# Attention key blocks shifted by 64, and the product with the gates on GpSimd

## What was changed

The key blocks of the bands start 64 keys earlier or later than the query blocks. A block of 128 queries then meets one block of 128 keys, from 64 before its first query to 64 after ("A" units, whole squares with two small corners zeroed), and two blocks of 64 keys, each with 64 queries: the keys from 64 to 127 of its own range with its later queries, and those from 128 to 65 before it with its earlier queries ("B" units for dilations 4 and 1 together, "b" for 16). LOW and HIGH are the partitions 0 to 63 and 64 to 127 of the scores. In the first half of the tokens dilation 16 stays as it was. The values are laid out to suit, with added loads for the edges; the masks follow; units are taken one at a time instead of in pairs, with shorter lags for the norms. The product with the gates goes from VectorE to GpSimd.

```diff
@@ units
-            for n in range(4 if b == 0 else 8):
-                units.append((s, "a", n, 0))
-            if b:
-                units.append((s, "p4", 4, 0))
-                units.append((s, "p1", 4, 0))
+            for n in H4:
+                if b:
+                    units.append((s, "b", n))
+                units.append((s, "a", n))
             for st in range(4 * b, 4 * b + 4):
-                for kind in ("d4", "d1"):
-                    for k in range(2):
-                        units.append((s, kind, st, k))
+                for kind in ("A4", "B", "A1"):
+                    units.append((s, kind, st))
...
+        def parts_of(g):
+            res = []
+            for i, (d, r, j) in enumerate(blocks_of(g)):
+                if halves(g):
+                    res.append((d, r, j, LOW, 64 * i, 1))
+                    if j:
+                        res.append((d, r, j, HIGH, 64 * i, 0))
+                elif d == 16 and j == 0:
+                    res.append((d, r, j, ALL, 128 * i, None))
+                else:
+                    res.append((d, r, j, ALL if j else HIGH, 128 * i, None))
             return res
...
-        ADD_LAG, SQ_LAG, SUM_LAG, Y_LAG = LAG, LAG + 2, LAG + 4, LAG + 6
+        ADD_LAG, SQ_LAG, SUM_LAG, Y_LAG = LAG, LAG + 2, LAG + 3, LAG + 5
@@ scores
-                for ks, qs, col, w in score_blocks(g):
+                for d, r, j, rows, col, half in parts_of(g):
+                    ks = keys(d, r, first_key(d, j, rows, half), rows.stop - rows.start)
+                    first, dims = queries(d, r, j, half)
+                    w = 128 if half is None else 64
                     for hh in range(2):
                         hp = slice(hh * 64, (hh + 1) * 64)
-                        ins = e.matmul(out=like(t[:, hh, col:col + w], qs[1]), lhsT=kTb[s % 2][hp, ks], rhs=query_ap(qTb[s % 2], hh * 64, *qs), start=True, stop=True)
+                        ins = e.matmul(out=like(t[rows, hh, col:col + w], dims), lhsT=kTb[s % 2][hp, ks], rhs=query_ap(qTb[s % 2], hh * 64, first, dims), start=True, stop=True)
@@ values
+                mine = parts_of(g)
+                if halves(g):
+                    now, then = [(g, p) for p in mine if p[3] is LOW], []
+                else:
+                    now, then = [(g, p) for p in mine if p[3] is ALL], [(g, p) for p in mine if p[3] is HIGH]
+                if g in half_unit:
+                    then += [(half_unit[g], p) for p in parts_of(half_unit[g]) if p[3] is HIGH]
+                elif kind == "A4" and not now:
+                    now, then = then, []
+                todo = now + then
+                if kind == "B" and n == 0:
+                    e.wait_ge(s_pv, g)
+                for i, (gp, (d, r, j, rows, col, half)) in enumerate(todo):
+                    if then and i == len(now):
+                        e.wait_ge(s_pv, half_unit[g] + 1)
+                    first, dims = sums(d, r, j, half)
+                    w = 128 if half is None else 64
                     for hh in range(2):
                         out = bass.AP(pO[G % 2], hh * 512 + first, [[1024, 128]] + dims)
-                        ins = e.matmul(out=out, lhsT=vb[:, hh * 64:hh * 64 + 128], rhs=like(prob(gp)[:, hh, col:col + w], dims), start=g in opens and n_ == 0, stop=g in closes and n_ + 1 == len(todo), skip_group_check=True)
+                        vb = value_tile(s, d, r, j, half)[rows, hh * 64:hh * 64 + 128]
+                        ins = e.matmul(out=out, lhsT=vb, rhs=like(prob[gp][rows, hh, col:col + w], dims), start=g in opens and i == 0, stop=g in closes and i + 1 == len(todo), skip_group_check=True)
@@ order on TensorE (ScalarE likewise)
-            for step in range(0, NSTEP, 2):
-                for g in pair(step):
-                    scores(g)
-                for g in (step - LAG, step - LAG + 1):
-                    if 0 <= g < NU and has_values(g):
-                        values(g)
-                    if g == step - LAG:
-                        for n in pair_sums_at(step, SUM_LAG):
-                            norm_sums(n)
+            for step in range(NSTEP):
+                if step < NU:
+                    scores(step)
+                if 0 <= step - LAG < NU:
+                    values(step - LAG)
+                for n in sums_at(step, SUM_LAG):
+                    norm_sums(n)
@@ masks on VectorE: units B and A1, one product of 1024 columns each; on GpSimd
+                if kind == "b":
...
+                    ins = e.tensor_tensor(out=t, in0=t, in1=mskB[:].rearrange("p h s q -> p h (s q)")[:, :, 0:256], op=ALU.mult)
+                else:
+                    t = prob[g][:].rearrange("p h (r q) -> p (h r) q", r=4)
+                    if kind == "a" and s < 4:
+                        ins = e.affine_select(out=t, in_=t, pattern=[[0, 8], [1, 128]], compare_op=ALU.is_ge, fill=0.0, base=0, channel_multiplier=-1)
+                    else:
+                        near, far = t[:, :, 0:64], t[:, :, 64:128]
+                        e.affine_select(out=near, in_=near, pattern=[[0, 8], [1, 64]], compare_op=ALU.is_ge, fill=0.0, base=64, channel_multiplier=-1)
+                        ins = e.affine_select(out=far, in_=far, pattern=[[0, 8], [-1, 64]], compare_op=ALU.is_ge, fill=0.0, base=0, channel_multiplier=1)
...
@@ GpSimd's order
+                for n in sums_at(step, Y_LAG):
+                    gate(n)
```

More of the change, by code:

```diff
@@ L63, in _const_table @@
     t = 4 * (q % 32) + q // 32
-    am = np.concatenate([(t >= k), (t <= k)], axis=1).astype(np.float32)
+    half = q[:, 0:64]
+    th = 4 * (half % 16) + half // 16
+    low = k < 64
+    am = np.concatenate([(k - 64 <= t) & (t <= k + 64)] + [np.where(low, k <= u, k - 64 >= u) for u in (half, th)], axis=1).astype(np.float32)
     c[:, C_AMASK:C_AMASK + 256] = am
@@ L84, in build @@
     qk_d = nc.dram_tensor("qk_scr", [8, 128, S], BF16, kind="Internal").ap()
-    v_d = nc.dram_tensor("v_scr", [S, 768], BF16, kind="Internal").ap()
+    v_t = nc.dram_tensor("v_scr", [S, 768], BF16, kind="Internal")
+    v_d = v_t.ap()
     sg_d = nc.dram_tensor("sg_scr", [4, 128, S], BF16, kind="Internal").ap()
@@ L202, in build @@
         AM = sb("AM", [128, 256], F32)
-        msk1 = sb("msk1", [128, 2, 4, 128], BF16)
+        mskA = sb("mskA", [128, 2, 4, 128], BF16)
+        mskB = sb("mskB", [128, 2, 8, 64], BF16)
         Pa = [sb(f"Pa{i}", [128, 2, 512], BF16) for i in range(5)]
[L205 to L208, removed]
+        PA4 = [sb(f"PA4_{i}", [128, 2, 512], BF16) for i in range(3)]
+        PB = [sb(f"PB_{i}", [128, 2, 512], BF16) for i in range(3)]
+        PA1 = [sb(f"PA1_{i}", [128, 2, 512], BF16) for i in range(3)]
         accF = [sb(f"accF{i}", [128, 2, 512], F32) for i in range(2)]
@@ L824, in act_p @@
                 values_a(st, 3)
+                if not more:
+                    e.dma_start(out=AM[:], in_=cst_d[:, C_AMASK:C_AMASK + 256]).then_inc(s_AM, 16)
                 norm(st, 2)
@@ L1146, in build @@
         NU = len(units)
-        at = {u: g for g, u in enumerate(units)}
         last_of = {u[0]: g for g, u in enumerate(units)}
-        last_a = {u[0]: g for g, u in enumerate(units) if u[1] == "a"}
+        last_a = {u[0]: g for g, u in enumerate(units) if u[1] in ("a", "b")}
         NSUM = 32
[L1152 to L1157, removed]
-            if d == 16:
[L1159 to L1164, removed]
+        LOW, HIGH, ALL = slice(0, 64), slice(64, 128), slice(0, 128)
@@ new lines, in keys, with queries @@
+        def keys(d, r, p0, count):
+            s0 = r + d * p0
+            return slice(s0, s0 + d * (count - 1) + 1, d)
+        def queries(d, r, j, half=None):
+            if d == 16:
+                return 128 * (r % 4) + r // 4 + (1024 * half if half else 0), [[512, 4 if half is None else 2], [4, 32]]
+            if d == 4:
+                return 512 * (j % 4) + 128 * r + (64 * half if half else 0), [[1, 128 if half is None else 64]]
+            return 512 * (j % 16 // 4) + 32 * (j % 4) + (16 * half if half else 0), [[128, 4], [1, 32 if half is None else 16]]
@@ L1166, in query_ap, with sums @@
+        def sums(d, r, j, half=None):
+            if d == 16:
+                return r // 4 + (256 * half if half else 0), [[128, 4 if half is None else 2], [4, 32]]
+            if d == 4:
+                return 128 * r + (64 * half if half else 0), [[1, 128 if half is None else 64]]
+            return 32 * (j % 4) + (16 * half if half else 0), [[128, 4], [1, 32 if half is None else 16]]
         def query_ap(t, half, first, dims):
@@ L1171, in like @@
                 return flat
[L1172 to L1182, removed]
-            b = s // 4
[L1184 to L1194, removed]
-            res = []
[L1196 to L1199, removed]
-            return res
@@ L1203, in cols_of @@
-        def cols_of(t, g):
[L1204 to L1217, removed]
@@ L1221, in pieces @@
[L1221 to L1252, removed]
```

(157 more changed lines are left out.)

89 lines of the change are left out of this document (26 added, 63 removed).

## The computation

```python
# per core: S = 4096 tokens, D = 1024, 8 attention heads of 64, window / dilation = 128 for each pattern
DILATED_PATTERNS = ((128, 1), (512, 4), (2048, 16))
hn = rmsnorm(x); proj = hn @ w_in                    # 1024 x 4096
aq, ak = partial_rotary(aq), partial_rotary(ak)
for window, d in DILATED_PATTERNS:                   # query t sees keys t, t-d, ..., t-window
    # on each of the d residue sequences: a causal band, 0 <= q - k <= 128
    scores = q @ k.T * 64 ** -0.5
    p = exp(where(band, scores, -inf) - max); o = p @ v; l = sum(p)
attn = sum(w_i * o_i) / sum(w_i * l_i)               # w_i = exp(max_i - max of all)
y_attn = head_rmsnorm(attn) * silu(ag)               # the product with the gates
y_hgrn = head_rmsnorm(hgrn2(hq, hf, hi)) * silu(hg)
out = final_rmsnorm(x + concat(y_attn, y_hgrn) @ w_out)
```

## The kernel as it stood

| what | before |
|---|---|
| time, median of 3 | 954.72 us (953.49 to 955.87) |
| profiled execution | 956.59 us, span of the slowest core 955.0 us |
| PE busy (matmuls) | 847.5 us, 89% (x5792) |
| ACT busy | 606.9 us, 64% |
| DVE busy | 594.1 us, 62% |
| POOL busy | 433.9 us, 45% |
| chain that ended last | PE 61%, DVE 11%, ACT 10%, issue 10%, DMA 5% |
| scores, L1471 | 936 matmuls, 82.4 us busy |
| values of d4 and d1, L1502 | 752 matmuls, 77.7 us busy |

### Its profile

How to read it: one execution, slowest core, us unless ns; L and a number is a source line. 1 busy time by engine, 2 the same in 40 slices (tenths; PEclk the granted TensorE clock), 3 DMA queues, 4 the chain that set the end, 5 groups by cost and what they waited for, 6 DMA issues and landing times.

```text
span 955.0 us, 20336 instructions; the slowest of 8 cores (942.9 to 955.0 us)
## 1 busy us (share of the span) xinstructions
PE 847.5 (89%) x5792; PEld 455.9 (48%) x5792; DVE 594.1 (62%) x888; ACT 606.9 (64%) x966; POOL 433.9 (45%) x474
## 2 busy tenths in 40 slices
PE   2888989999999999999999787887798888899996
PEld 1344445445444444454454444554465565544443
DVE  5366385475475464653752522888876777787766
ACT  3455457466466565674574456988889889854444
POOL 5252355455366147255452464564686676500000
PEclk9999999999999999999999897988999999999999
DMA  9995523415215125124122456567775863689996
GB/s 186 175 212 130 142 67 106 116 45 147 70 58 165 45 73 150 38 89 144 40 73 57 117 144 178 100 143 166 208 190 152 191 163 81 192 233 309 301 324 252
DMA packets 126874, 137.85 MB, mean 144 GB/s; under 512 B 67120, under 2 KB 108848, under 8 KB 126256
## 3 DMA queue, kind: packets, MB, share of 16 engines
q1 hardware_dynamic: 106528, 107.85, 39.0%
q0 software_dynamic: 10112, 12.58, 8.3%
q10 hardware_dynamic: 10128, 16.12, 6.3%
HBM read 104.55 MB, written 42.47 MB: 154 GB/s over the span
## 4 chain that ended last, share of the span: by engine, by line
PE 61%; DVE 11%; ACT 10%; issue 10%; DMA 5%; ACTq 1%; POOL 1%; DVEq 1%; SPq 0%; another core or an unknown queue 0%; POOLq 0%
PE pp L473 25%; PE pO L1502 7%; PE pp L471 6%; PE pc L1449 6%; PE pc L1451 6%; DMA W_ak<-w_in 5%; PE psc L1471 4%; ACT P L1532 4%; DVE CUM L912 3%; ACT Pa L1532 1%; PE ptr L497 1%; DVE accF L1596 1%; DVE Y1b L1607 1%; DVE P L1579 1%; ACT E L733 1%
## 5 line engine op out<-in xcount | busy, mean ns | idle before, releaser
L1532 ACT ACTIVATE P<-psc 128x1024 bf16<-128x1024 f32 (+2 forms) x128 | 114.8, 955 | 17.3 <-PE psc L1471 17.1
L1067 POOL TENSOR_TENSOR qdec<-QS,E 128x512 bf16<-128x512 f32 x32 | 46.1, 1440 | 142.8 <-ACT E L736 106.9
L1471 PE MATMUL psc<-qTb,kTb 64*128 64x128 bf16 (+1 forms) x936 | 82.4, 290 | 25.9 <-ACT P L1532 15.5
L1502 PE MATMUL pO<-P,V 128*128 128x128 bf16 (+1 forms) x752 | 77.7, 250 | 11.2 <-ACT LNRb L1547 4.5
L1059 POOL TENSOR_SCALAR stB<-stS,gt 128x128 bf16<-128x128 f32 x96 | 56.3, 601 | 64.4 <-DVE stS L966 64.4
L904 DVE CAST Vt<-pp 128x512 bf16<-128x512 f32 x32 | 21.4, 686 | 102.1 <-PE pp L471 101.7
L1653 POOL TENSOR_SCALAR_AFFINE_SELECT P<-P 128x512 bf16<-128x512 bf16 x64 | 54.8, 861 | 61.9 <-ACT P L1532 61.9
L1075 POOL TENSOR_TENSOR yh<-Y,SG 128x512 bf16<-128x512 f32 x32 | 50.2, 1598 | 64.0 <-ACT SG L668 64.0
L1471 PEld LDWEIGHTS psc<-qTb,kTb 64*128 64x128 bf16 x936 | 43.3, 125 | 56.3 <-issue 51.0
L1502 PEld LDWEIGHTS pO<-P,V 128*128 128x128 bf16 x752 | 54.5, 105 | 32.8 <-issue 29.4
L1449 PE MATMUL pc<-WO,yT 128*128 128x512 bf16 x256 | 65.7, 379 | 0.0
(11 more groups left out here) (154 smaller groups left out, 1910.4 us busy)
## 6 DMA issues: line engine op xcount, KB each, us to landing
zt<-x SPq DMA_DIRECT2D x32, 512.0 KB, 11.9
out<-zt SPq DMA_DIRECT2D x32, 512.0 KB, 11.8
xt<-x ACTq DMA_DIRECT2D x24, 512.0 KB, 6.2
V<-v_scr SPq DMA_DIRECT2D x14, 768.0 KB, 9.1
v_scr<-vst SPq DMA_DIRECT2D x32, 192.0 KB, 1.9
qk_scr<-qst SPq DMA_DIRECT2D x32, 128.0 KB, 2.4
qk_scr<-kst SPq DMA_DIRECT2D x32, 128.0 KB, 2.3
yh_scr<-yh SPq DMA_DIRECT2D x32, 128.0 KB, 5.3
```

The source lines that it names most:

```text
L1471: ins = e.matmul(out=like(t[:, hh, col:col + w], qs[1]), lhsT=kTb[s % 2][hp, ks], rhs=query_ap(qTb[s % 2], hh * 64, *qs), start=True, stop ...
L1502: ins = e.matmul(out=out, lhsT=vb[:, hh * 64:hh * 64 + 128], rhs=like(prob(gp)[:, hh, col:col + w], dims), start=g in opens and n_ == 0, s ...
L1532: e.activation(out=cols_of(prob(g)[:], g), in_=cols_of(psc[ring_of_unit[g] % 2][:], g), func=AF.Exp, scale=0.125).then_inc(s_exp, 1)
```

## Expected

The prediction took ScalarE's exponentials to set the attention's pace, TensorE close behind; of 36 us saved over eight stretches it kept half to two thirds, about 20 us, for a likeliest 935 us, range 917 to 958 us.

## On the chip

Slower: a run takes 3.8% more time than it did.

The changed kernel takes 991.1 and 992.2 us in its undisturbed runs, against 953.5 to 955.9 us before: ratio 1.0384, 95% interval 1.0356 to 1.0412. The prediction was 935 us (917 to 958).

A forecast was written before the change was run, and what follows sets the result against it.

The forecast's parts named there:

- ScalarE sets the pace, and 36 us of exponentials go: Attention part: ScalarE busiest, 45.85 and 44.88 of 50 us; exponentials save 3.0 us per early, 6.1 per late stretch, 36 us.
- VectorE, said to bound nothing: Attention part: VectorE gives up 32 products of 0.88 us, which neither bounds nor gains much.
- TensorE needs 24 us per early and 28 us per late stretch: Attention matmuls go from 2,112 to 4,016 at 30 to 40 ns per small one, filling TensorE as much as ScalarE.
- that same sum of TensorE's time: Attention stretches: TensorE needs about 24 us early and 28 us late, against ScalarE's 25.5 and 27.8 us with its norms.
- Half to two thirds of the gain stays after imperfect hand-overs: Attention part: two equally full engines, ScalarE and TensorE, hand over imperfectly, keeping about 20 of 36 us.
- The strongest way to the other side: Attention: each 64-column piece costs 60 ns, TensorE needs 31 and 39 us per stretch, kernel near 975 us; chance of slower 0.14.
- GpSimd has room for the gates: Attention part: 32 products of 0.88 us leave VectorE; even at twice that GpSimd, at 28.45 and 31.76 of 50 us, has room.

## Afterwards

### Why the prediction was wrong

The main cause of the slowdown is the granted clock of TensorE. The small pieces keep TensorE busy, but each works on half or a quarter of its array, and once the clock has fallen to its lower level, 1.2 GHz, they do not bring it back. From 585 to 850 us the mean granted clock is 0.92 to 0.96 in the kernel before and 0.72 to 0.78 in the changed one, and TensorE is then the engine that sets the pace: a late stretch (one pair of heads in the second half of the tokens) takes 41.5 us at a clock of 0.66, and 31.7 us at 1.00 in a kernel with nearly the same instructions. With the same instructions, but the small value products over all 128 rows instead of 64, the ratio to the kernel before falls from 1.0384 to 1.0156 (972.3 us), at a clock of 0.88 to 0.94 and with more stops of TensorE than in the changed kernel. A matmul of 512 columns added to every unit tells the same: over the full array the clock rose to 0.88 to 0.96 and the kernel took 992.2 us in spite of 31 us of added work; over a sixteenth of the array it was 0.67 to 0.78, on one core 0.51 from 700 to 850 us, with hardly a stop, and the kernel took 1058.6 us.

A second cause adds to it: TensorE stops 5 to 8 times per core for about 1 to 5 us, 13.5 us per core, where the kernel before never does. All 51 of these stops end 1.3 to 1.7 us after a 16 KB packet of the instruction queue has landed, so TensorE waits there for its own instructions. With most of the value loads left out the stops fell to 5.7 us per core and the kernel took 976.3 us; with the value loads thinned and the small value products over all rows it took 953.3 us against 956.9 us of the kernel before on that chip (ratio 0.9962, interval 0.9944 to 0.9981). The stops cost twice, by themselves and by the falls of the clock that begin at them: 38 of the 63 falls of the changed kernel begin in a stop or within 2.5 us after it. What makes the instructions late, beside the value loads, stays open.

Point by point:

- ScalarE sets the pace, and 36 us of exponentials go. The exponentials went as counted: their durations add up to 176.8 us per core before and 139.8 after. ScalarE's busy time fell by less, as exponentials that follow at once overlap by about 0.1 us: 26.1 to 23.4 us early and 30.9 to 26.2 us late on one core, 2.6 and 4.7 us, where the prediction had 3.0 and 6.1, or about 29 us over eight stretches. In the late stretches of the changed kernel it was no longer the fullest engine: TensorE was, at the lower clock.
- VectorE, said to bound nothing, was missed in the early stretches. There it was as busy as ScalarE before (25.9 and 26.1 of 29.8 us, mean of the cores), and it is the busiest engine at the upper clock: 24.9 us to ScalarE's 23.4 in a stretch of 27.8 us of the changed kernel. An early stretch could then gain little more than the 2 us that it did gain at the upper clock, from 29.8 to 27.6 us with thinned loads and full rows. This is read from busy times; no run took work off VectorE alone.
- TensorE needs 24 us per early and 28 us per late stretch with 30 to 40 ns for a small matmul. At the upper clock it was busy 21.3 and 28.1 us: close for the late ones, some 3 us too high for the early ones. Sixteen 64-column value products took 0.63 us there.
- The step that failed is that same sum of TensorE's time: its durations all came from rows at the upper clock and were added as if the clock would stay, and the price of a lower clock was put at nothing. A late stretch was summed to 28 us of TensorE; in the changed kernel it was busy about 35 us, at a mean clock of 0.7. The sixteen products that take 0.63 us at the upper level take 1.03 us at the lower one. The prediction saw that columns stayed and instructions doubled; it did not see that the same columns now use half of the rows, or a quarter of the array.
- Half to two thirds of the gain stays after imperfect hand-overs, about 20 us. Too high even with clock and stops mostly put right: with thinned loads and full rows the kernel gained 4 us. Its stretches gain 2.2 us early and 1.0 us late; in a late one at full clock TensorE is busy 28.1 of 31.7 us, which leaves little of ScalarE's 4.7 us. Counted from first to last exponential the attention gained 11.5 us, of which 4.0 us go by a later begin and 3.3 us between it and the output product.
- The strongest way to the other side was 60 ns for each small piece and 975 us. The side was right and TensorE was the right engine; the mechanism was wrong, as pieces are cheap at the upper clock, and the measured time lies above that case as well.
- GpSimd has room for the gates. Right: its product takes 1.2 us, and with it back on VectorE the ratio to the kernel before was 1.0419 (1.0351 to 1.0488) against 1.0384.

### What to carry to other kernels

When a change cuts matmuls into pieces of fewer rows or output partitions, price TensorE at both clock levels, not from rows at the upper one: equal columns in smaller tiles are less of the array at work, and the clock may not come back after the next lull. Here 141 us per core passed at the lower level instead of 28. Look for lulls that a doubled instruction count can bring, above all while the DMA engines are full. Where ScalarE is the full engine and TensorE is at 80%, work saved on ScalarE is worth at most what TensorE and VectorE leave, at the clock TensorE will then have.

### What the runs showed of the hardware

- A busy TensorE can stay at 1.2 GHz: with thin matmuls added it was busy 147.7 of 150 us at a mean granted clock of 0.51. With as many added columns over the full array the same 150 us had 0.96.
- The two heads' score pieces and their two key halves overlap in the array. Core 5 of the changed kernel, at the upper clock:

```profile
640.44 0.56 PE L1463 MATMUL psc<-qTb,kTb 64*64 64x64 bf16 x32
```

  Thirty-two matmuls of 64 columns pass in 0.56 us, where one after another their columns alone would take 32 x 64 / 2.4 GHz = 0.85 us. The Trainium skill, page "TensorE: Matmul & The Clock Gate", section "Part 3: Packing small matmuls — row/col tiling", says that matmuls at different tile positions of the array run concurrently; the trace agrees with this row. So the small scores cost TensorE little time at the upper clock; what they alone do to the clock no run tried, as only the value products were widened.
- Stops of 1 to 5 us inside a run of matmuls, with no semaphore awaited, came only in the kernels with about twice the matmuls in this part. All 51 of the changed kernel end 1.26 to 1.70 us after a packet of the instruction queue has landed, and they stand at twelve places, a multiple of about 117 attention matmuls apart. The queue moved 14 more packets for 1,904 more pairs of weight load and matmul, an estimate of 3,808 / 14 = 272 instructions to a packet.
